# Stick-breaking attention: the dense tile of the next heads moved from behind the value products to the front of each step

**Trace summary.** The page is one execution under the profiler, slowest core; times in us unless marked ns, Lnnn a source line. Parts: engine busy times, 40 slices in busy tenths (PEclk is TensorE's granted clock), DMA queues, the critical chain, the costliest instruction groups (busy, mean ns, idle before and its releaser), DMA issues.

```text
span 2678.9 us, 41461 instructions
## 1 busy us (share of the span) xinstructions
PE 2526.5 (94%) x16510; PEld 2085.8 (78%) x16510; DVE 1136.3 (42%) x2009; ACT 1055.7 (39%) x2157; POOL 836.7 (31%) x538
## 2 busy tenths in 40 slices
PE   7999999999978888889999989999999999999999
PEld 6877788888755545556988869999999887788887
DVE  7856874332241111112466662222277776512212
ACT  5446555532222211123355554332334555542231
POOL 0004654222310232100411007655541110465563
PEclk9999999999989999999999999999999999999999
DMA  4332222423459999996211113333322111233331
GB/s 144 86 87 82 89 63 64 117 82 100 177 212 408 426 426 426 426 422 276 87 48 56 48 32 88 95 88 89 94 87 71 49 49 40 64 101 96 100 96 63
DMA packets 314193, 378.78 MB, mean 141 GB/s; under 512 B 10496, under 2 KB 284160, under 8 KB 289424
## 3 DMA queue, kind: packets, MB, share of 16 engines
q1 hardware_dynamic: 312848, 371.91, 39.5%
q0 software_dynamic: 1152, 4.19, 0.4%
HBM read 371.81 MB, written 4.26 MB: 140 GB/s over the span
## 4 chain that ended last, share of the span: by engine, by line
PE 73%; DMA 12%; DVE 8%; ACT 4%; issue 2%; POOL 0%; SPq 0%; ACTq 0%; DVEq 0%; POOLq 0%
DMA early<-in_w_up_e 11%; PE bank L2506 7%; PE bank L2507 7%; PE bank L2508 7%; PE bank L2000 5%; PE bank L3014 4%; PE bank L3013 4%; PE bank L3015 4%; PE bank L449 4%; PE bank L451 4%; PE bank L450 4%; DVE early L690 2%; PE bank L1205 1%; PE bank L867 1%; PE bank L3283 1%
## 5 line engine op out<-in xcount | busy, mean ns | idle before, releaser
L2481 POOL TENSOR_TENSOR split<-keep,split 128x1024 fp32r<-128x1024 f32 x143 | 353.6, 2473 | 479.2 <-ACT split L2455 479.2
L2506 PE MATMUL bank<-x_hi,split 128*128 128x264 f32 (+1 forms) x1280 | 396.2, 310 | 0.7 <-DVE x_lo L2543 0.7
L2507 PE MATMUL bank<-x_lo,split 128*128 128x264 f32 (+1 forms) x1280 | 391.3, 306 | 0.0
L2508 PE MATMUL bank<-x_hi,split 128*128 128x264 f32 (+1 forms) x1280 | 391.1, 306 | 0.0
L2455 ACT ACTIVATE split<-keep 128x1024 fp32r<-128x1024 f32 x192 | 201.1, 1051 | 260.9 <-PE bank L3015 246.1
L2000 PE MATMUL bank<-early 128*64 128x256 f32 x2048 | 235.0, 382 | 41.5 <-DMA early<-in_w_up_e 33.1
L2000 PEld LDWEIGHTS bank<-early 128*64 128x64 f32 x2048 | 164.6, 137 | 122.8 <-issue 70.5
L2506 PEld LDWEIGHTS bank<-x_hi,split 128*128 128x128 f32 x1280 | 242.5, 189 | 13.4 <-DVE x_lo L2543 1.5
L2507 PEld LDWEIGHTS bank<-x_lo,split 128*128 128x128 f32 x1280 | 242.6, 190 | 10.5 <-issue 0.2
L2508 PEld LDWEIGHTS bank<-x_hi,split 128*128 128x128 f32 x1280 | 241.6, 189 | 10.0
L3051 DVE TENSOR_TENSOR mlp<-mlp,bank 128x264 f32<-128x264 f32 (+1 forms) x96 | 49.5, 515 | 308.9 <-ACT mlp L3030 308.9
(11 more groups left out here) (499 smaller groups left out, 5980.2 us busy)
## 6 DMA issues: line engine op xcount, KB each, us to landing
early<-in_w_gate_e SPq DMA_DIRECT2D x64, 1024.0 KB, 11.0
early<-in_w_up_e SPq DMA_DIRECT2D x64, 1024.0 KB, 11.8
early<-in_w_down_e SPq DMA_DIRECT2D x64, 1024.0 KB, 12.5
early<-in_w_in SPq DMA_DIRECT2D x68, 512.0 KB, 3.7
keep<-in_mlp_w_in SPq DMA_DIRECT2D x64, 512.0 KB, 4.0
keep<-in_mlp_w_out SPq DMA_DIRECT2D x64, 512.0 KB, 3.6
keep<-in_a_w_qkv SPq DMA_DIRECT2D x24, 512.0 KB, 4.7
early<-decay_rows SPq DMA_DIRECT2D x16, 512.0 KB, 3.8
```

The costliest lines, as they stand in the source:

```text
L2481: e.tensor_tensor(lo, x, whole(hi), ALU.subtract).then_inc(*u.free(sig_, "lo", n))
L2506: e.matmul(o, hi[:, k, :], xh, start=k == 0, stop=False, skip_group_check=True)
L2507: e.matmul(o, hi[:, k, :], xl, start=False, stop=False, skip_group_check=True)
L2508: m = e.matmul(o, lo[:, k, :], xh, start=False, stop=k == 7, skip_group_check=True)
```

**Starting point.**

| | before |
|---|---|
| time, median of three (lowest to highest) | 2684.41 us (2683.78 to 2685.79) |
| the profiled execution: its own time; span of its trace | 2680.73 us; 2678.9 us |
| TensorE busy, whole span | 2526.5 us (94%) |
| VectorE, ScalarE, GpSimd busy | 1136.3, 1055.7, 836.7 us |
| mean granted TensorE clock | 0.989 |
| TensorE busy in the six stretches of 40 us from 1360 to 1600 us (attention of this layer) | 36.46, 37.95, 38.39, 38.90, 35.20, 31.72 us |

**Task.**

```python
hn = rmsnorm(h, a_norm_g[i])
qkv = (hn @ a_w_qkv[i]).reshape(B, T, 3, SB_HEADS, SB_HEAD_DIM)
...
z = jnp.einsum('bhqd,bhkd->bhqk', qb, kf) * scale
past = key_pos[None, :] < q_pos[:, None]
log_keep = jnp.where(past, jax.nn.log_sigmoid(-z), 0.0)
after = lax.cumsum(log_keep, axis=3, reverse=True) - log_keep
w = jnp.where(past, jnp.exp(jax.nn.log_sigmoid(z) + after), 0.0)
out = jnp.einsum('bhqk,bhkd->bhqd', w, v)
...
h = h + merge_heads(o) @ a_w_o[i]
```

**Change tried.** The list is made in another order. In each of the first 27 steps the dense tile stands before the step's `z` and `sv` instead of behind them. All engines follow the list, so it moves on all of them. Steps 27 to 38 have no dense tile and are as before; buffers, instructions and their number are the same.

```diff
         for step in range(39):
-            ATTA += [(f, step - lag) for f, lag in (("z", 0), ("sv", 3)) if 0 <= step - lag < 36]
             if step < 27:
                 ATTA.append(("lin", (step // 9 + 1, step % 9)))
+            ATTA += [(f, step - lag) for f, lag in (("z", 0), ("sv", 3)) if 0 <= step - lag < 36]
             if step in PARTSA:
                 ATTA.append(("first", PARTSA.index(step)))
             if step in (12, 21, 30):
                 ATTA.append(("split", step // 9 - 1))
             if 0 <= step - 2 < 36:
                 ATTA.append(("t", step - 2))
```

**Forecast.** TensorE was taken to set the pace in the 27 steps with a dense tile. New waits of 36 us minus 9 us covered gave +27 us, to 2711 us, 8 in 10 between 2695 and 2727.

**Effect.** Slower: a run takes 1.2% more time than it did.

| | before | after |
|---|---|---|
| time, median of four | 2685.10 us (2683.78 to 2687.22) | 2718.81 us (2717.51 to 2720.79) |
| ratio, with its 95% interval | | 1.0124 (1.0110 to 1.0138) |
| the profiled execution: its own time; span | 2680.73 us; 2678.9 us | 2720.79 us; 2719.0 us |
| TensorE busy, whole span | 2526.5 us | 2542.7 us |
| mean granted TensorE clock | 0.989 | 0.984 |

The kernel became slower by 33.7 us, 1.24%. The profiled execution of the kernel before was 3.1 us faster than the fastest of its four runs, and that of the changed kernel was the slowest of its four, so the spans differ by more, 40.1 us. Most of it falls where the order changed. From the end of the last tile ahead of step 0 (1327.64 and 1330.18 us) to the scores of step 27 (1527.31 and 1561.50 us) the kernel before needs 199.7 us and the changed one 231.3 us: 31.6 us more.

The account below looks back on a forecast made before the run.

Parts of the forecast that it names:

- The new wait: In the 27 dense-tile steps: transposes wait for a bank freed by ScalarE's copy behind the softplus, 36 us over three rounds.
- step 12: Value products end at 1419.37 against 1422.02 on ScalarE, less 0.3 us: TensorE would stall 2.4 us.
- The smaller waits: Stalls of the transposes in six of every nine steps, 0.5 to 1.4 us each.
- The waits that the move covers: Scores waiting for value tile evictions, value products for exponentials: about 7 us back, up to 2.5 us more from other stalls.
- The clock: More TensorE idle time could bring more stretches at the lower granted clock, which would add time; no size given.
- The part behind step 26: The tail of the stretch with dense tiles, after step 26: nearly unchanged.
- The other side: ScalarE's copy isn't awaited because banks fall otherwise, only covered waits show: about 2676 us; chance of faster 0.08.

**Why the prediction was right.**

**Main cause.** The kernel became slower, 2718.81 us against 2685.10 us (ratio 1.0124, interval 1.0110 to 1.0138), because the move took the dense tile away from between the value products and the transposes. In most steps the transposes, or the dense tile behind them, need the PSUM bank that the value products just written still occupy. ScalarE frees it with a copy that stands in its list behind the softplus of the step's scores, up to 3.6 us of work. TensorE waits 33.1 us for this copy in 27 steps; before, a dense tile of 3 to 6 us covered it. With nothing changed but ScalarE's order, the copy ahead of the softplus, the kernel with the dense tile in front took 2678.52 us, 37 us less by its ratio to the kernel before (0.9985 against 1.0124), and the waits for the copy fell to 0.4 us.

- **The new wait, forecast at 36 us: right, at 33.1 us.** The prediction counted which unit last held each PSUM bank and read two steps from the old trace, 3 us of wait where the softplus is longest and 2.4 us in step 12; they came out at 3.00 and 2.32 us. The smaller waits were put somewhat too high, at six of 0.5 to 1.4 us in nine steps; there were five of 0.2 to 1.3 us. The profile gives 9.0 of the 33.1 us under the name of a VectorE instruction, but these waits end when the copy ends. The Trainium skill, "PSUM — Partial Sum Buffer", section "Engine vs sequencer instructions", says that ScalarE's queue is strictly first in, first out; the trace agrees: the copy's input was there at 1557.60 us, and it started only at 1560.88, as the softplus was ending.
- **The waits that the move covers, forecast at 7 us and up to 2.5 more: right.** The 11.1 us that TensorE waited in this stretch before (5.4 for the eviction of the last value tile, 2.5 for the suffix sums, 1.4 for exponentials, the rest small) are all gone. What the dense tile in front is worth without its new wait shows between two kernels that both have the copy ahead of the softplus: 2678.52 us with the tile in front, 2686.56 us with the tile behind, 8.0 us, about the 7 to 9.5 us forecast. Against the kernel before, 2682.55 us in those runs, less is left, ratio 0.9985 (0.9976 to 0.9995), since the copy ahead costs something in the old order.
- **The clock: named as something that would add, and left out of the sum; this is the missing term.** Forecast were 27 us more, measured in the stretch 31.6: 22 us more waiting, and 9.6 us more of TensorE's own work. The granted clock of the stretch fell from 0.98 to 0.95, and clock not granted grew from 3.4 to 12.0 us, which is 8.6 of the 9.6 us. Behind waits of 2.3 and 3.0 us it was 0.52 and 0.65, that is mostly the lower of its two levels, 1.2 instead of 2.4 GHz, for 3 to 4 us. The old trace already had two such stretches of about 1.7 us of clock each, behind waits of 1.5 us, so a term for the nine longest new waits could have been put into the sum; eight of the nine were followed by one. The Trainium skill, "TensorE: Matmul & The Clock Gate", section "HAM oscillation — how this bites in real kernels", describes bursts that run at the low clock after each wait for a DMA; the trace agrees behind eight of the nine waits, with waits for another engine's copy in place of a DMA, and not behind the ninth, of 2.32 us in step 12.
- **The part behind step 26, forecast as nearly unchanged: its waits were, its time was not.** In the profiled executions it took 4.1 us longer, with 13.7 us idle against 14.0, and a mean clock of 0.91 against 0.96. How much of this the change causes is open.
- **The time: 2711 us forecast, 2718.81 measured, inside the range of 2695 to 2727.** The other side, that the banks would fall otherwise and the time be about 2676 us, did not happen; but 2678.52 us is what the kernel takes once the copy is out of the way.
- **The rivals.** That the cost comes from the dense tile delaying ScalarE and VectorE, which now take it first too, is refuted twice: with it ahead everywhere and only the copy moved the kernel is fast, and with it ahead on TensorE alone 30.6 of the 33.1 us of waits return in the same rows, to the tenth, and the time is 2784.08 us. That value products and transposes back to back cost by themselves is refuted by the order scores, dense tile, value products, transposes: 2684.70 us, 4.2 us of waits for the copy. The copy moved in the kernel before gave 2686.56 us, ratio 1.0014 (1.0003 to 1.0025), so it is no gain by itself.

**What to carry to other kernels.**

When an item moves in a software pipeline, look not only at the waits that it will cover but at the pair of items that it leaves side by side: which buffer does the second take from the first, who frees it, and what stands ahead of the freeing instruction in that engine's list. Count ring slots per step to find the previous user of each bank, and compare the end of the data with the end of the freeing instruction in the old trace; here that gave the two waits worked out this way within 0.1 us (3 and 2.4 us forecast, 3.00 and 2.32 measured). The remedy was to put the short freeing copy ahead of the long work on its engine; in the old order, where the dense tile covered the copy, the same step cost 0.14%. And an order is a matter of all engines: the same move on TensorE alone cost 101.5 us instead of 34.

**What the runs showed of the hardware.**

Waits of 2.3 to 3.0 us, with short matmuls ahead of them, were in eight of nine cases followed by a granted clock of about half for 3 to 4 us. Behind the one of 2.26 us in step 3 it was 0.52 over 3.4 us, and a value tile took 4.5 instead of 3.1 us, so such a wait cost about 1.4 us more than its own length. The ninth, of 2.32 us in step 12, had the same kinds of matmuls around it, and the clock behind it stayed at 1.00:

```profile
1441.40:1445.40 4.00, 4.00 (x32) 3.06 (x33) 2.82 (x4) 2.48 (x5) 2.77 (x2) 1.00 0.02 4
```

Nor is a wait of over 2 us needed. In the kernel before, the clock fell within 3 us behind the waits of 1.50 us (at 1390.51) and 1.49 us (at 1459.37) for the last value tile:

```profile
1392.00:1395.00 3.00, 3.00 (x16) 3.00 (x17) 2.97 (x3) 2.32 (x4) 1.55 (x1) 0.59 0.01 3
1461.00:1464.00 3.00, 3.00 (x15) 3.00 (x16) 2.97 (x3) 2.17 (x4) 1.70 (x1) 0.50 0.02 5
```

In the kernel with the dense tile between scores and value products two waits of 1.48 us (at 1434.08 and 1501.71) were not followed by a fall. In the changed kernel, in the 22 us from 1376 to 1397.6, with waits of 0.2, 0.4 and 1.3 us, the clock stayed at 1.00:

```profile
1376.00:1397.60 21.60, 19.68 (x171) 16.27 (x170) 10.57 (x22) 10.44 (x25) 0.00 (x0) 1.00 0.00 1
```

So the length of a single wait does not tell whether the clock will fall; these runs do not show what else decides it.
